# A streaming encoder layer with 32 experts: the step from up to down in two halves, and expert weights in 4 MB transfers

## The diff under test

The piece from up to down runs in two halves of 256 columns: VectorE's two operations, two transposes each into a bank of its own, and ScalarE's copy. The down projection begins once the first half is there, and on odd experts the second gather sits in the middle of it. The refill of expert 0's first gate piece goes out as two transfers of 1 MB, the first after two of the eight steps. For experts 10 to 31 every matrix comes as one transfer of 4 MB, with 32 KB for a partition, issued when TensorE has read the whole matrix before it and counted on one semaphore; the buffers of the second up (`xm`, `late`) become neighbours for it. Around experts 17 and 30, and for the up and down of expert 31, halves or quarters remain. The weights are laid out in HBM with a whole matrix's row of a partition in one piece (`laid_out`). The last residual moves ahead of expert 30.

```diff
+            def load_part(dst, src, arrived):
+                sp.dma_start(dst.rearrange("p c n -> p (c n)"), src).then_inc(arrived, 16)
+            def load_whole(dst, src, arrived):
+                sp.dma_start(dst, src.rearrange("o p n -> p (o n)")).then_inc(arrived, 16)
...
-            with sp.Fori(0, EARLY) as pair:
+            for used, back, i in ((first_used, first_back, 0), (gate_used, gate_loaded[0][0], 1)):
+                sp.wait_ge(used, 1)
+                sp.nop(nofuse=True)
+                sp.dma_start(w_gate[0][0][:, 2 * i:2 * i + 2, :].rearrange("p c n -> p (c n)"),
+                             w_gu[2, 0, :, 2 * i * D:(2 * i + 2) * D]).then_inc(back, 16)
+            refill(gate_full, 1, load_gate, 1, 0, 2)
+            up_pieces(0, 0, 2)
+            down_pieces(1, 1)
+            gate_pieces(1, 1, 3)
+            up_pieces(1, 1, 3)
+            down_pieces(2, 2)
+            with sp.Fori(1, EARLY) as pair:
...
+            def next_gate(g, p, e):
+                sp.wait_ge(gate_full, g + 1)
+                sp.nop(nofuse=True)
+                load_whole(whole_gate[p], w_gu[bass.ds(e, 1), 0], gate_loaded[p][1])
+            def next_up(g, p, e):
+                sp.wait_ge(up_full, g + 1)
+                sp.nop(nofuse=True)
+                load_whole(whole_up[p], w_gu[bass.ds(e, 1), 1], up_loaded[p][1])
+            def next_down(g, e):
+                sp.wait_ge(down_full, g)
+                sp.nop(nofuse=True)
+                load_whole(whole_down, w_dn[bass.ds(e, 1)], down_loaded[1])
...
-                gate_pieces(g, p, e)
-                down_pieces(g + 1, e_down)
-                if up_whole:
-                    up_pieces(g, p, e)
+                next_gate(g, p, e)
+                next_down(g + 1, e_down)
+                if up_too:
+                    next_up(g, p, e)
...
-            with sp.Fori(BETWEEN, more_pairs) as pair:
-                    refill(up_full, g, load_up, 1, 1 - p, (g + 1) & (E - 1))
-                    down_pieces(g + 1, (g + 1) & (E - 1))
-                    gate_pieces(g, p, (g + 2) & (E - 1))
-                    refill(up_used, g + 1, load_up, 0, p, (g + 2) & (E - 1))
+            def in_need(g, p):
+                sp.wait_ge(up_full, g)
+                sp.nop(nofuse=True)
+                load_whole(whole_up[1 - p], w_gu[bass.ds((g + 1) & (E - 1), 1), 1], up_loaded[1 - p][1])
+                next_down(g + 1, (g + 1) & (E - 1))
+                next_gate(g, p, (g + 2) & (E - 1))
+            next_up(2 * BETWEEN - 1, 1, 2 * BETWEEN + 1)
+            refill(down_used, 2 * BETWEEN + 1, load_part, w_down[0], w_dn[2 * BETWEEN + 1, :, 0:4 * D], turn_down)
+            refill(down_full, 2 * BETWEEN + 1, load_part, w_down[1], w_dn[2 * BETWEEN + 1, :, 4 * D:8 * D], down_loaded[1])
+            next_gate(2 * BETWEEN, 0, 2 * BETWEEN + 2)
+            in_need(2 * BETWEEN + 1, 1)
+            with sp.Fori(BETWEEN + 1, one_less) as pair:
+                for p in range(2):
+                    in_need(2 * pair + p, p)
+            in_need(2 * one_less, 0)
+            for k, used, arrived in ((0, up_used, late_up), (1, up_full, up_loaded[0][1])):
+                refill(used, 2 * one_less + 1, load_part, w_up[0][k], w_gu[E - 2, 1, :, 4 * k * D:4 * (k + 1) * D], arrived)
+            next_down(2 * more_pairs, E - 2)
+            next_gate(2 * one_less + 1, 1, E - 1)
+            refill(up_full, 2 * more_pairs, load_up, 0, 1, E - 1)
...
+                    if c == 1:
+                        mm.then_inc(first_used, 1)
...
-                pe.wait_ge(act_ready, g + 1)
-                for j in range(4):
-                    mm = nc.tensor.transpose(bank_a[:, j * P:(j + 1) * P], act_rows[:, j * P:(j + 1) * P], ident)
-                mm.then_inc(actT_full, 1)
-                if first:
-                    pass
-                elif p == 0 or last:
+                for k, b in enumerate((bank_a, bank_b)):
+                    pe.wait_ge(act_ready, 2 * g + 1 + k)
+                    for j in (2 * k, 2 * k + 1):
+                        mm = nc.tensor.transpose(b[:, j * P:(j + 1) * P], act_rows[:, j * P:(j + 1) * P], ident)
+                    mm.then_inc(actT_full, 1)
+                if not first and (p == 0 or last):
                     scatter(1 - p, 1)
-                else:
-                    gather(1)
...
-                half_rows(bank_d, lambda c: actT[:, c % 4, c // 4, :], w_down, arrived, counts, down_used, down_full)
+                step = DC // len(arrived)
+                for i in range(DC):
+                    k, h, j = i // 4, i // 2 % 2, 2 * (i // 4) + i % 2
+                    if i % 4 == 0:
+                        pe.wait_ge(actT_ready, 2 * g + 1 + k)
+                    if i == 4 and p == 1 and not last:
+                        gather(1)
+                    if i % step == 0:
+                        pe.wait_ge(arrived[i // step], counts[i // step])
+                    for n in range(2):
+                        mm = nc.tensor.matmul(bank_d[64 * n:64 * n + 64, :], actT[:, j, h, :],
+                                              w_down[k][:, i % 4, n * 512:(n + 1) * 512],
+                                              start=(i == 0), stop=(i == DC - 1), skip_group_check=True)
...
             add_residual(0)
-            expert(more_pairs, 0)
             add_residual(1)
+            expert(more_pairs, 0, late=True)
             expert(more_pairs, 1, last=True)
...
-                chain(V.tensor_scalar(zu, bank[B_BANK][:, :], LIMIT, -LIMIT, ALU.min, ALU.max))
-                V.scalar_tensor_tensor(out=act_rows, in0=zu, scalar=1.0, in1=swish, op0=ALU.add, op1=ALU.mult).then_inc(act_ready, 1)
+                for k in range(2):
+                    cols = slice(k * 256, k * 256 + 256)
+                    chain(V.tensor_scalar(zu[:, cols], bank[B_BANK][:, cols], LIMIT, -LIMIT, ALU.min, ALU.max))
+                    V.scalar_tensor_tensor(out=act_rows[:, cols], in0=zu[:, cols], scalar=1.0, in1=swish[:, cols],
+                                           op0=ALU.add, op1=ALU.mult).then_inc(act_ready, 1)
...
-    a["w_gate_up"] = a["w_gate_up"].reshape(E, 2, 4, P, 2, D).transpose(0, 4, 1, 3, 2, 5).reshape(E, 2, 2, P, 4 * D)
-    a["w_down"] = a["w_down"].reshape(E, 2, 4, P, D).transpose(0, 1, 3, 2, 4).reshape(E, 2, P, 4 * D)
+    a["w_gate_up"] = a["w_gate_up"].reshape(E, DC, P, 2, D).transpose(0, 3, 2, 1, 4).reshape(E, 2, P, DC * D)
+    a["w_down"] = a["w_down"].reshape(E, 2, 2, 2, P, D).transpose(0, 4, 2, 1, 3, 5).reshape(E, P, DC * D)
```

More of the change, by code:

```diff
@@ L42 @@
 EARLY, BETWEEN = 4, 8
+HALVES = EARLY + 1
 LIMIT, ALPHA = 7.0, 1.702
@@ L179, in layer_kernel @@
         hres = sb("hres", TT * D)
-        xm = sb("xm", SLOT)
+        gains_late = sb("gains_late", G_PAD + 2 * SLOT)
+        gT, late = gains_late[:, 0:G_PAD], gains_late[:, G_PAD:G_PAD + SLOT]
+        xm = gains_late[:, G_PAD + SLOT:G_PAD + 2 * SLOT]
         xn, memo = xm[:, 0:TT * D], xm[:, TT * D:2 * TT * D]
-        gains_late = sb("gains_late", G_PAD + SLOT)
-        gT, late = gains_late[:, 0:G_PAD], gains_late[:, G_PAD:G_PAD + SLOT]
         aT = late[:, 0:DC * S]
@@ L197, in layer_kernel @@
         route = sb("route", 12 * TT * E)
-        nit = sb("nit", 1, I32)
+        nit = sb("nit", 2, I32)
         def v3(t, a, at=0, n=None, rows=slice(None)):
@@ L249, in layer_kernel @@
         w_down = [slot(4, 4, 4 * D), slot(5, 4, 4 * D)]
+        whole_gate = [slots[:, 0:2 * SLOT], mid[:, 0:2 * SLOT]]
+        whole_up = [slots[:, 2 * SLOT:4 * SLOT], gains_late[:, G_PAD:G_PAD + 2 * SLOT]]
+        whole_down = slots[:, 4 * SLOT:6 * SLOT]
         def st(i, n=2):
@@ L326, in layer_kernel @@
         first_chosen, first_seats, counted, wr_ready = [sem(n) for n in ("first_chosen", "first_seats", "counted", "wr_ready")]
+        first_used, first_back = sem("first_used"), sem("first_back")
+        turn_down, late_up = sem("turn_down"), sem("late_up")
         seats_ready = sem("seats_ready")
@@ L406, in load_piece @@
                 sp.dma_start(dst.rearrange("p c n -> p (c n)"), src.rearrange("o p n -> p (o n)")).then_inc(arrived, 16)
+            def load_part(dst, src, arrived):
+                sp.dma_start(dst.rearrange("p c n -> p (c n)"), src).then_inc(arrived, 16)
+            def load_whole(dst, src, arrived):
+                sp.dma_start(dst, src.rearrange("o p n -> p (o n)")).then_inc(arrived, 16)
             def load_gate(k, p, e):
-                load_piece(w_gate[p][k], w_gu[bass.ds(e, 1), 0, k], gate_loaded[p][k])
+                load_piece(w_gate[p][k], w_gu[bass.ds(e, 1), 0, :, 4 * k * D:4 * (k + 1) * D], gate_loaded[p][k])
             def load_up(k, p, e):
-                load_piece(w_up[p][k], w_gu[bass.ds(e, 1), 1, k], up_loaded[p][k])
+                load_piece(w_up[p][k], w_gu[bass.ds(e, 1), 1, :, 4 * k * D:4 * (k + 1) * D], up_loaded[p][k])
             def load_down(k, e):
-                load_piece(w_down[k], w_dn[bass.ds(e, 1), k], down_loaded[k])
```

(100 more changed lines are left out.)

## What the kernel has to compute

```python
def moe_ffn(a, w_router, b_router, w_gate_up, b_gate_up, w_down, b_down):
    b, s_len, d = a.shape                       # 1, 256, 1024
    t = a.reshape(-1, d)
    logits = (t @ w_router + b_router).astype(jnp.float32)
    top_v, top_i = lax.top_k(logits, TOP_K)     # 4 of 32
    top_w = jax.nn.softmax(top_v, axis=-1)
    gates = jnp.sum(jax.nn.one_hot(top_i, N_EXPERTS, dtype=jnp.float32) * top_w[..., None], axis=1)
    y = jnp.zeros_like(t)
    for e in range(N_EXPERTS):
        gu = t @ w_gate_up[e] + b_gate_up[e]    # w_gate_up[e]: 1024 x 2048
        gate = jnp.minimum(gu[:, :D_EXPERT], SWIGLU_LIMIT)
        up = jnp.clip(gu[:, D_EXPERT:], -SWIGLU_LIMIT, SWIGLU_LIMIT)
        act = gate * jax.nn.sigmoid(SWIGLU_ALPHA * gate) * (up + 1.0)
        y = y + gates[:, e:e + 1] * (act @ w_down[e] + b_down[e])
    return y.reshape(b, s_len, d)
```

## Where the time went without the edit

| | |
|---|---|
| time, median of 3 runs | 1136.32 us (1135.46 to 1136.41) |
| the profiled execution's own time | 1133.06 us |
| its span in the trace | 1131.3 us |
| TensorE matmuls busy | 1082.7 us (96%) |
| VectorE, ScalarE busy | 241.7 us, 168.2 us |
| read from HBM | 432.81 MB, 384 GB/s over the span |
| granted TensorE clock | 0.995 |

### One profiled run, no edit

How to read it: one execution, slowest core, us unless ns; L and a number is a source line. 1 busy time by engine, 2 the same in 40 slices (tenths; PEclk the granted TensorE clock), 3 DMA queues, 4 the chain that set the end, 5 groups by cost and what they waited for, 6 DMA issues and landing times.

```text
span 1131.3 us, 13373 instructions
## 1 busy us (share of the span) xinstructions
PE 1082.7 (96%) x5272; PEld 469.1 (41%) x5272; DVE 241.7 (21%) x645; ACT 168.2 (15%) x350; POOL 4.1 (0%) x11
## 2 busy tenths in 40 slices
PE   9999999999999999999999899999999999999996
PEld 5878747534343434243433232433332323332432
DVE  1337623421221212121211120212111212121012
ACT  1315514211110101010101010101010101010102
POOL 0000100000000000000000000000000000000000
PEclk9999999999999999999999999999999999999999
DMA  9456149599999999999999999999999999999996
GB/s 372 177 239 245 64 169 370 200 412 426 429 428 427 428 429 429 428 428 430 429 428 427 428 431 428 428 428 429 430 428 428 429 430 428 427 428 430 428 424 256
DMA packets 33125, 434.16 MB, mean 384 GB/s; under 512 B 3920, under 2 KB 4304, under 8 KB 6992
## 3 DMA queue, kind: packets, MB, share of 16 engines
q1 hardware_dynamic: 32528, 431.78, 90.4%
q10 hardware_dynamic: 576, 2.10, 0.5%
HBM read 432.81 MB, written 1.05 MB: 384 GB/s over the span
## 4 chain that ended last, share of the span: by engine, by line
PE 64%; DMA 32%; DVE 1%; SPq 1%; issue 1%; ACT 0%; DVEq 0%; ACTq 0%
PE bank L900 35%; DMA xm<-in_w_gate_up 18%; DMA slots<-in_w_down 11%; PE bank L526 7%; PE bank L872 4%; DMA gains_late<-in_w_gate_up 3%; PE bank L673 2%; PE bank L913 2%; PE bank L560 2%; PE bank L515 1%; PE bank L890 1%; PE bank L771 1%; PE bank L749 1%; PE bank L549 1%; SPq L406 1%
## 5 line engine op out<-in xcount | busy, mean ns | idle before, releaser
L900 PE MATMUL bank<-slots,work 128*64 128x512 f32 x2016 | 450.7, 599 | 24.1 <-DMA slots<-in_w_down 12.0
L900 PEld LDWEIGHTS bank<-slots,work 128*64 128x64 f32 x2016 | 140.8, 137 | 319.1 <-issue 278.9
L1428 DVE TENSOR_SCALAR work<-bank 128x512 f32<-128x512 f32 x32 | 22.1, 692 | 516.3 <-PE bank L900 512.6
L900 PE MATMUL bank<-mid,work 128*64 128x512 f32 x512 | 114.5, 596 | 4.9 <-DMA mid<-in_w_gate_up 4.9
L900 PEld LDWEIGHTS bank<-mid,work 128*64 128x64 f32 x512 | 34.9, 137 | 83.4 <-issue 70.0
L913 PE MATMUL bank<-work 64*128 64x512 f32 x256 | 67.9, 628 | 0.7 <-ACT work L1678 0.7
L1439 DVE TENSOR_SCALAR work<-bank 128x512 f32<-128x512 f32 x32 | 22.1, 692 | 189.2 <-PE bank L900 189.2
L900 PE MATMUL bank<-xm,work 128*64 128x512 f32 x256 | 57.9, 594 | 3.2 <-DMA xm<-in_w_gate_up 3.2
L900 PE MATMUL bank<-gains_late,work 128*64 128x512 f32 x256 | 58.5, 598 | 0.6 <-DMA gains_late<-in_w_gate_up 0.6
L1678 ACT ACTIVATE work<-bank 128x512 f32<-128x512 f32 x32 | 19.1, 597 | 267.2 <-PE bank L900 267.2
L872 PE MATMUL bank<-work,hres 128*128 128x128 f32 x480 | 58.5, 275 | 0.0
(11 more groups left out here) (214 smaller groups left out, 678.9 us busy)
## 6 DMA issues: line engine op xcount, KB each, us to landing
slots<-in_w_gate_up SPq DMA_DIRECT2D x64, 2048.0 KB, 29.1
slots<-in_w_down SPq DMA_DIRECT2D x62, 2048.0 KB, 22.4
mid<-in_w_gate_up SPq DMA_DIRECT2D x32, 2048.0 KB, 28.0
gains_late<-in_w_gate_up SPq DMA_DIRECT2D x16, 2048.0 KB, 29.5
xm<-in_w_gate_up SPq DMA_DIRECT2D x15, 2048.0 KB, 33.0
slots<-in_w_qk SPq DMA_DIRECT2D x1, 4096.0 KB, 25.1
slots<-in_w_mem_kv SPq DMA_DIRECT2D x1, 4096.0 KB, 14.4
slots<-in_w_o SPq DMA_DIRECT2D x1, 4096.0 KB, 22.2
```

The lines of the kernel that those rows point to most:

```text
L900: mm = nc.tensor.matmul(b[64 * n:64 * n + 64, :], lhsT(c), w[c // 4][:, c % 4, n * 512:(n + 1) * 512], start=(first and c == 0), stop=(c = ...
L1428: V.tensor_scalar(zg, bank[A_BANK][:, :], LIMIT, None, ALU.min).then_inc(gate_ready, 1)
```

## Forecast, written ahead of the run

The prediction took the weight transfers to set the pace in the expert stage, with the DMA engines full. Start -1.8, tail +1.8 and rate -2.3 us summed to -2.3 us, so 1134.0 us, range 1129.5 to 1138.0.

## Measured

Run time stayed within half a per cent, down by 0.16%.

| | before | changed |
|---|---|---|
| median of 20 runs each | 1134.43 us (1132.90 to 1136.41) | 1132.91 us (1131.20 to 1134.88) |
| ratio to before, 95% interval | | 0.9984 (0.9978 to 0.9990) |
| the profiled execution's own time, its span | 1133.06 us, 1131.3 us | 1134.88 us, 1133.0 us |
| granted TensorE clock in it | 0.995 | 0.995 |

By the ratio the change makes the kernel 0.16% faster, 1.8 us, clear of the noise but small; the two medians differ by 1.5 us. A second set of 12 runs gave 0.9989 (0.9979 to 0.9999). The profiled execution of the changed kernel took 2.0 us more than its median and the one of before 1.4 us less, so the two spans can't be subtracted; the stages can.

The account below looks back on a forecast made before the run.

Parts of the forecast that it names:

- Rate: Experts 10 to 31, some 645 us of stream: doubled row length gives 0.3 to 0.5%, taken as 0.35%, or -2.3 us.
- the strongest way to a slower end: Longer rows give no rate, refill-order change leaves a gap of two to three us, plus later tail: 1140 us; slower 0.16.
- Start: Expert stage start: first refill after two of eight gate steps instead of four, stream about 1.8 us earlier, -1.8 us.
- Tail: Expert 31: whole last gate lands near 1098.8 us, up starts 2.1 us later, halved chain returns 0.3; net +1.8 us.
- The halved chain: Between up and down: returns about 0.3 us at expert 31; saved work ahead of it only makes TensorE wait longer.

## Looking back

### Why the time came out as forecast, and the sum behind it did not

The time forecast was 1134.0 us, 2.3 us below the 1136.3 us measured then; the kernel took 1132.91 us, 1.8 us (ratio 0.9984) below the kernel before in the same session. Size and sign held. The sum behind them did not: its terms had other sizes in the traces, a gap in the stream and most of the gain of the halved chain were not in it, and that the errors cancelled to within 1 us was luck.

**The main cause.** The gain is that of the two small parts, and the large part of the diff, the 4 MB transfers, comes out even. With the halved chain and the two 1 MB refills alone, and all transfers in 2 MB pieces, the kernel took 0.9984 of the time before (0.9974 to 0.9993), as the whole change does (0.9984, and 0.9989 in a second set). Adding the whole-matrix refills and waits, but with rows of 16 KB, made it 1.0012 (1.0003 to 1.0022), 0.28% or about 3.2 us worse; that step also brings the new layout in HBM and the residual's earlier place. The 32 KB rows then bring it back to 0.9984, another 0.28%. Each of these differences is uncertain by some 0.14%. The whole-matrix waits also went with a lower clock: the mean granted clocks were 0.990 to 0.994 with them and rows of 16 KB, and 0.996 to 0.999 with the small parts alone. So the same median is reached in two ways. The shortest of 12 executions with the small parts alone took 1132.87 us, as the shortest of 99 of the kernel before (1132.90); what went are long ones (up to 1135.17 us against 1138.08). The shortest of 32 of the changed kernel took 1131.20 us, and its longest 1135.58.

**Rate: forecast 0.35% of the stretch, -2.3 us.** The direction was read from the slower slices with 1 MB pieces. A packet of 32 KB took 1.2183 us against two times 0.6149 us, 0.93% less, and the stream ran at 432 GB/s instead of 428. Over the roughly 645 us of experts 10 to 31 that is 6 us, more than twice the term; at the end of the kernel about 3 us of it were left. So the term was too small by packets, and near its size by time. The Trainium skill (DMA: Bandwidth & Descriptors, Where 436 GB/s comes from) gives the 16 ports together 435 GB/s; the 432 here agrees with that as a ceiling. By that figure, as an estimate, less than 1% is left for still longer rows.

**The hole: named only as the strongest way to a slower end.** The forecast had a gap of two to three us where the order of refills changes. It came: 1.9 and 2.1 us at 724 us in two traces, where before there was none. With one down buffer and refills of 4 MB, the next down is issued only when TensorE has read the whole one before it; at expert 17 TensorE needed 29.1 us of work with no wait, about what the three matrices in the queue last (12.6 MB at 432 GB/s). A half-clock stretch at 687 us stood ahead of it in both traces; in a trace without one, with only the last four whole matrices in halves, the hole was 0.5 us. The kernel before had such a stretch at 684 us too, and lost no transfer time by it: its refills went out by halves. The slack that the halves held was what the long rows were paid with.

**Start: forecast -1.8 us, measured -0.7 us in a pair of traces.** In the trace with the two small parts alone the stream restarts 2.2 us earlier than before (220.6 against 222.8 us), but its last weight lands only 0.7 us earlier (1117.35 against 1118.07 us). The step that failed in them: an earlier transfer was counted as an earlier stream. The next refill waits for the whole gate to be read, at 226.18 us, and the DMA view of 218 to 252 us (40 slices of 0.85 us) shows the 2 MB run out before it starts, at slices 12 and 13:

```profile
GB/s 0 0 0 202 241 395 414 280 357 434 347 164 231 424 443 424 424 386 289 463 424 443 405 386 482 443 443 386 405 289 424 308 424 463 347 463 405 463 386 424
```

By medians the two 1 MB refills alone gave 0.9986 (0.9977 to 0.9996), 0.5 to 2.6 us, which holds both figures; what the term is worth over many executions stays open.

**Tail: forecast +1.8 us net, measured +2.5 us.** Last weight to end of down went from 3.1 to 5.6 us. The forecast took the last gate alone, landing whole near 1098.8 us and followed by 14 us of gate and up; the trace has that (1098.69 us, 13.91 us). But that gate had landed at 1098.0 us (issued at 1069.29 us, 28.7 us from issue to landing). TensorE was late already: it had no wait left after the up of expert 29 landed whole at 1049 us. The step that failed is the 0.3 us that the halved chain was to return: from the end of the last up to the start of down it is 3.3 us in both kernels (1110.88 to 1114.16 us before, 1112.60 to 1115.93 after). The rest is that up ended 2.4 us later against the last weight, where 2.1 was forecast. With the last four whole matrices in halves the distance was 4.4 us and the kernel took 0.9965 (0.9954 to 0.9976).

**The halved chain: forecast 0.3 us at the end and nothing ahead of it.** Alone it gave 0.9988 (0.9979 to 0.9998), about 1.4 us. The step that failed: that work saved ahead of the last expert only makes TensorE wait longer for weights. What the runs show beside it is the clock. Of 79 executions of the kernel before, the 10 with a mean granted clock above 0.9965 took 1133.2 us in the median, and the 38 at 0.9925 or less took 1136.1 us. With the halved chain alone all 12 had 0.995 to 0.999. They took 1134.1 us in the median, no less than the 1133.8 us of the 24 executions of the kernel before at 0.995 or more. So the work saved shows no gain by itself; the executions at a low clock are what is missing.

The stretches are at half of full speed, 1.2 instead of 2.4 GHz, and last 3.4 us or twice that. The Trainium skill (TensorE: Matmul & The Clock Gate, Part 1) has the same two states. In the one trace of the kernel before, three waits of TensorE for the weights of a down took 2.6 us each, and both such stretches of the expert stage began about 1 us after one of them. In the one trace with the halved chain alone the same three waits took 1.3 to 1.9 us, and no stretch came. So the path that the traces suggest is that shorter waits keep the clock up; but the third wait of 2.6 us had no stretch behind it, so its length alone does not decide. That the longer executions of the kernel before lost their time through these stretches is a reading; its trace is of an execution of 1133.06 us.

What stays open is how the 0.16% divides between the halved chain (0.9988) and the first refill (0.9986 alone); together they gave 0.9984, and the intervals overlap. The sizes above come from single traces, overlap in part, and do not add up to 1.8 us.

### What to carry to other kernels

A larger transfer buys rate at the price of slack: it lands later as a whole, and its buffer comes free later. Measure both sides apart, by sending the large piece as two at the same moment; here they were about 3 us each and cancelled. Use large pieces where the queue is deep, and go back to halves for the last few pieces, where the time from the last byte to the end is what counts: here that gave 0.9965 in place of 0.9984. More halves ahead of the place where the order of refills changes are the next thing to try; no run here did. Before moving a transfer ahead of another, look which buffer has no second copy: whatever passes in front of that one's refill delays it by its own length.

### What the hardware showed that was not expected

- The packet of 16 KB had not yet reached the stream's full rate: 0.6149 us, against 1.2183 us for 32 KB, 0.93% for the same bytes.
- One wait of 3.8 us for a transfer, to 746.2 us, came with 6.8 us at half clock from 744.9 us, and the projection behind it took 9.82 us instead of 7.09.
- Equal pauses did not bring equal clocks: after TensorE stood still 1.24 and 0.73 us at expert 0 the clock fell to half in one trace and stayed full in another.
- The time of a kernel bound by its transfers still went with TensorE's clock: the medians of its executions with high and low mean clock lie 2.9 us apart (1133.2 and 1136.1 us), more than the whole change brought.
